# A hybrid decoder layer: the first weight casts are asked for after the first input rows, and VectorE awaits two constant tables later

## The edit

Two things change. GpSimd's queue waits for the four row blocks between the load of `cst` and the first cast. VectorE waits for `cst` and `cstf` no longer ahead of its first branch step, but in its HGRN2 part, ahead of the first scan that reads `cstf`. Everything else, SyncE's order with the stores of the kept pieces included, is as it was.

```diff
         def pool(e):
             e.dma_start(out=cst[:], in_=cst_d).then_inc(*land("cst"))
+            for i in range(4):
+                e.wait_ge(*on(f"xfirst{i}"))
             for p in range(NX):
                 w = 8 * X_COLS[p][1]
                 e.dma_start(out=first[p][:, 0:w], in_=wx[p, :, 0:w]).then_inc(*land(f"first{p}", 0, p))
@@ dve_hgrn
             cmask = chunk_mask(g)
             for s in range(12):
                 yield 1.5
+            e.wait_ge(*on("cst"))
+            e.wait_ge(*on("cstf"))
             for j in range(5):
@@ dve
-            for name in ("zero", "gmix", "cst", "cstf"):
+            for name in ("zero", "gmix"):
                 e.wait_ge(*on(name))
```

## The program it belongs to

```python
h = _rmsnorm(x, norm_mix_g)
u = jnp.einsum('btd,dc->btc', h, w_in)       # columns: 2048 for HGRN2, 1792 for RWKV-7, 2048 gates
o_a, s_a_new = _hgrn2_branch(u_a, lb, hgrn_norm_w, s_a)
o_b, s_b_new = _rwkv7_branch(u_b, u_b_prev, s_b, mu_shift, ...)
y_a = o_a.astype(x.dtype) @ w_a_out
y_b = o_b.astype(x.dtype) @ w_b_out
x = x + (gate_a * y_a + gate_b * y_b) @ w_out
h2 = _rmsnorm(x, norm_mlp_g)
x = x + jnp.square(jax.nn.relu(h2 @ w_up)) @ w_down
y = _rmsnorm(x, norm_final_g)
```

## Baseline

| | before |
|---|---|
| median time, us | 1905.18 |
| profiled execution: time / span of its slowest core, us | 1914.58 / 1912.9 |
| spans of the eight cores, us | 1891.4 to 1912.9 |
| PE busy, us (share) | 1507.1 (79%) |
| DVE busy, us (share) | 849.1 (44%) |
| ACT busy, us (share) | 737.1 (39%) |
| DMA, MB (mean GB/s) | 243.52 (127) |

### One profiled run, no edit

How to read it: one execution, slowest core, us unless ns; L and a number is a source line. 1 busy time by engine, 2 the same in 40 slices (tenths; PEclk the granted TensorE clock), 3 DMA queues, 4 the chain that set the end, 5 groups by cost and what they waited for, 6 DMA issues and landing times.

```text
span 1912.9 us, 33519 instructions; the slowest of 8 cores (1891.4 to 1912.9 us)
## 1 busy us (share of the span) xinstructions
PE 1507.1 (79%) x13424; PEld 733.9 (38%) x13424; DVE 849.1 (44%) x1517; ACT 737.1 (39%) x1344; POOL 68.1 (4%) x112
## 2 busy tenths in 40 slices
PE   0775768989789889897899798978997854889945
PEld 0332652443344424432454244334542322454432
DVE  1257334264834352558443525474444245434231
ACT  1544444264524343545243425452333233421221
POOL 1000000000000010000000000000001001000000
PEclk9866557987999989978999899799997876799967
DMA  9924004893658543313232543131222847113387
GB/s 203 213 83 110 2 4 112 187 221 92 168 96 190 148 182 121 130 56 107 68 103 76 183 121 110 66 110 68 90 79 89 252 164 193 45 62 117 120 287 263
DMA packets 41605, 243.52 MB, mean 127 GB/s; under 512 B 4720, under 2 KB 5104, under 8 KB 22128
## 3 DMA queue, kind: packets, MB, share of 16 engines
q1 hardware_dynamic: 21024, 138.12, 21.1%
q0 software_dynamic: 15824, 71.80, 18.3%
q10 hardware_dynamic: 4608, 31.46, 5.0%
HBM read 227.49 MB, written 48.44 MB: 144 GB/s over the span
## 4 chain that ended last, share of the span: by engine, by line
PE 61%; DVE 16%; ACT 9%; DMA 8%; issue 6%; SPq 0%; ACTq 0%; DVEq 0%; POOL 0%; POOLq 0%
PE ps L1037 13%; PE ps L1025 10%; PE ps L993 9%; PE ps L601 5%; PE ps L714 4%; DMA sb_yring<-wbf 3%; PE ps L1004 2%; DMA sb_cstf<-cstf 2%; PE ps L802 1%; PE ps L693 1%; PE ps L790 1%; PE ps L682 1%; PE ps L878 1%; DVE sb_arx L1536 1%; PE ps L867 1%
## 5 line engine op out<-in xcount | busy, mean ns | idle before, releaser
L1025 PE MATMUL ps<-sb_hT,sb_yring 128*128 128x512 bf16 (+1 forms) x1280 | 271.9, 367 | 10.3 <-DMA sb_yring<-wbf 7.4
L1037 PE MATMUL ps<-sb_yring,sb_ary 128*128 128x512 bf16 (+1 forms) x1088 | 264.3, 391 | 11.2 <-DMA sb_yring<-wbf 5.8
L1662 DVE TENSOR_TENSOR sb_ary<-sb_ary 128x512 bf16<-128x512 f32 (+1 forms) x160 | 95.0, 596 | 162.7 <-ACT sb_ary L1342 162.1
L993 PE MATMUL ps<-sb_hT,sb_yring 128*128 128x512 bf16 (+1 forms) x640 | 145.7, 378 | 20.0 <-DMA sb_yring<-wbf 9.6
L1025 PEld LDWEIGHTS ps<-sb_hT,sb_yring 128*128 128x128 bf16 x1280 | 108.7, 105 | 137.0 <-issue 49.5
L1342 ACT ACTIVATE sb_ary<-ps 128x512 f32<-128x512 f32 (+1 forms) x160 | 83.1, 522 | 190.1 <-PE ps L1025 189.0
L1037 PEld LDWEIGHTS ps<-sb_yring,sb_ary 128*128 128x128 bf16 (+1 forms) x1088 | 101.5, 100 | 131.8 <-issue 32.4
L1637 DVE SCALAR_TENSOR_TENSOR sb_ary<-sb_ary,ps 128x512 f32<-128x512 f32 (+1 forms) x80 | 47.4, 594 | 227.1 <-PE ps L993 198.3
L1669 DVE TENSOR_TENSOR sb_ary<-sb_ary,ps 128x512 f32<-128x512 f32 (+1 forms) x68 | 46.7, 687 | 149.2 <-PE ps L1037 149.1
L714 PE MATMUL ps<-sb_hT,sb_xring 128*128 128x512 bf16 (+1 forms) x448 | 93.5, 368 | 21.2 <-DVE sb_arx L1466 11.8
L601 PE MATMUL ps<-sb_hT,sb_xring 128*128 128x512 bf16 (+1 forms) x448 | 93.2, 359 | 15.0 <-DMA sh_s<-sb_arx 7.2
(11 more groups left out here) (277 smaller groups left out, 2336.0 us busy)
## 6 DMA issues: line engine op xcount, KB each, us to landing
sb_yring<-wbf SPq DMA_DIRECT2D x72, 1024.0 KB, 6.1
sb_xring<-wbfx ACTq DMA_DIRECT2D x28, 1024.0 KB, 6.8
sb_yring<-wbf SPq DMA_DIRECT2D x32, 768.0 KB, 6.2
sb_yring<-wy POOLq DMA_DIRECT2D x18, 1024.0 KB, 13.1
wbf<-sb_yring SPq DMA_DIRECT2D x18, 1024.0 KB, 7.7
sb_ary<-xp POOLq DMA_DIRECT2D x16, 512.0 KB, 8.9
y_p<-sb_ary POOLq DMA_DIRECT2D x16, 512.0 KB, 4.8
sb_yring<-wy POOLq DMA_DIRECT2D x8, 768.0 KB, 11.7
```

The source lines that it names most:

```text
L993: m = e.matmul(p, w(at, k), rhs, start=k == 0, stop=k == ng - 1)
L1025: m = e.matmul(p, wu[:, k, (fb % 4) * 128:(fb % 4 + 1) * 128], h[:, k, 0:n], start=k == 0, stop=k == 7)
L1037: m = e.matmul(p, Y.aT[:, k, i * 128:i * 128 + r], wd[k // 8][:, k % 8, :], start=k == 0, stop=k == 15)
L1662: e.tensor_tensor(Y.aT[:, s % 16, 0:n], rl, rl, ALU.mult)._wait_ge(*on("rl", b, s)).then_inc(*inc("aT", b, s))
```

## On the chip

Run time went down by 1.1%.

| | before | after |
|---|---|---|
| median time, us | 1904.45 (4 runs) | 1883.04 (4 runs) |
| ratio after / before, 95% interval | | 0.9887 [0.9868, 0.9907] |
| profiled execution: time / span of its slowest core, us | 1914.58 / 1912.9 | 1879.66 / 1878.0 |
| PE / DVE / ACT busy, us | 1507.1 / 849.1 / 737.1 | 1472.7 / 849.2 / 738.1 |
| DMA, MB (mean GB/s) | 243.52 (127) | 243.52 (130) |

The kernel is faster by 1.1%, 21.4 us between the medians. The work is the same: the bytes, VectorE's time and ScalarE's time agree.

What follows compares the result with a forecast made beforehand. The prediction took the start as bound by transfers, and through them by the first norm. TensorE done with four pieces at about 62 us instead of 83.9 gains 22: 1905.2 - 22 = 1883 us, between 1873 and 1893.

Steps and rivals of the forecast that it cites:

- The mechanism: At the kernel's start, the rows pass first and cstf leaves VectorE's way; norm done at about 23 us instead of 51.
- two waits of VectorE: Before VectorE's first scaling: last row block (squared 37.28 us, factors by 38.9) and cstf (landed 38.1 us after issue), almost level.
- When the rows land: First norm's input: 2.0 MB of rows with 0.7 MB of gain and constants, last row block at 11 to 15 us.
- some 200 GB/s: Transfer rate assumed for rows, gain and constants at the start, giving about 13 us.
- What the weights give back: First projection: first piece lands at about 24 us, fourth at about 54; TensorE done at about 62 instead of 83.9.
- The 10 us for a piece: Weight casts at the start: about 10 us for a full piece, from stores going out between 18.8 and 87.7 us.
- Whether it reaches the end: Second projection, begun at about 123 us: its pieces would still be early, so the 22 us reach the end.
- The strongest way to the other side: At the start: DMA engines half idle, pieces 12 us late, gaps cost TensorE's clock; end at about 1912 us.

## Looking back

### Why the prediction was right

The forecast was 1883 us from 1905, a gain of 22; measured were 1883.04 and 21.4. The mechanism was right. That the two times agree to a tenth of a microsecond is luck: several terms were off by 1 to 4 us and in part made up for one another, the saving near 160 us was 20.0 us in the mean of the cores and not 22, and the end shows 1.4 us more than that, which is not explained.

**The main cause.** The weight casts no longer run beside the input rows, so the first norm, and with it TensorE's first work, comes earlier. With the casts asked for at 2.3 us the last row block was squared at 37.28 us; with the casts behind the rows, at 15.17. Making GpSimd wait for the rows and changing nothing else gave a ratio of 0.9886 [0.9869, 0.9903], the whole of the change's 0.9887. By the Trainium skill, page "DMA: Bandwidth & Descriptors", section "Queues, rings and completion order", each DMA engine goes round-robin, a packet at a time, between the queue rows that have work. The trace agrees that the two queues share the engines: beside the casts the last two 512 KB row blocks were squared 8.1 and 7.8 us after the one before (at 21.41, 29.52 and 37.28 us), and without them 1.5 and 1.4 us (at 12.24, 13.77 and 15.17 us). That the turns go by packets no run here shows.

**What bounded the start before.** The forecast named two waits of VectorE as nearly level, for the last row block, squared at 37.3 us, and for the constant table cstf, which landed shortly before 43.67. That was right: with only VectorE's waits moved, its start fell back to the rows, at 38.7 us, and the kernel took 0.9966 [0.9950, 0.9982], 4.9 us at the start and about 6.5 at the end. With the rows in front, cstf came at 17 us, and where VectorE waited for it made no difference (ratio 0.9886 with its waits left in place, 0.9887 with them moved). So the two edits do not add up: 6 us alone for the second, nothing on top of the first.

**When the rows land.** Put at 11 to 15 us, the last row block was squared at 15.17 us, the late end. The norm was to be done at about 23 us and was done at 24.0. The forecast had 2.7 MB pass at some 200 GB/s. The half-microsecond slices of the trace add up to about 3.2 MB by 15.0 us, since a part of the tables asked for behind the rows travelled along, at a mean of about 245 GB/s from 2.0 us on: two misses that nearly cancel.

**What the weights give back.** The forecast took the first weight piece at 24 us, the fourth at 54, and TensorE done with four at 62 instead of 83.9, 22 us earlier. Measured on the slowest core: 27.8, 53.7 and 63.4, 20.5 us earlier. The first piece was 4 us later than forecast: the request came at 15.7 us, not 13, and the piece 12.1 us behind it, not 11. The fourth was right, since the three pieces after the first took 25.9 us and not 30. (The 10 us for a piece was itself rounded down: 68.9 us for six and a half pieces are 10.6 us each, by which the fourth would have been put at 56.) And TensorE took 9.5 us for the fourth, where 8 were counted.

Before the change the fourth piece had landed at 42.7 us, ahead of the norm, and TensorE waited for none. Casting later moved it to 53.7 us, and TensorE waited 4.95 us for the first piece and 2.48 us for the fourth. Over the eight cores VectorE gained 26.7 us, TensorE's start 23.5 and its fourth piece 20.6: the 6.1 us between are the price of casting later. That it is the delivery of the pieces that sets this was shown from both sides. With the stores of the kept copies held back until the fourth piece had landed, that piece came at 45.5 us, TensorE waited for no piece but the first and was done with four 3.3 us earlier than in the changed kernel (58.7 against 61.9 us, means of the same four cores); the ratio was 0.9858 [0.9835, 0.9881]. With the casts released after one row block, the norm came 10.5 us later than in the change, TensorE waited for no piece, and only 2.8 us of it were left at the first RWKV-7 transposes, near 160 us (0.9897 [0.9882, 0.9912]).

**Whether it reaches the end.** The forecast let the saving through unchanged, as the pieces of the second projection would still be early. They were: the last of the eight landed at 93.1 us, and TensorE took up the second projection at 103.7 us and, on the slowest core, waited for no piece. At 160 us the saving was 20.0 us in the mean of the cores, and 21.4 us at the end; over the five kernels tried, what was saved by then and what was saved at the end differ by at most 2.6 us.

**The strongest way to the other side.** It had DMA engines half idle until the first cast, and a clock lowered by the gaps in TensorE's work, with an end at 1912 us. The engines were not idle: in the first 20 us they moved 237 GB/s where it had been 166. Of the clock a small part was seen. Four of the eight cores, the slowest among them with a granted clock of 0.60 from 54 to 58 us, took 9.1 to 9.5 us for the fourth piece, where the others took 7.85, which makes 0.8 us in the mean of the eight; whether the wait just before brought it is open. The two slow stretches that follow had granted clocks of 0.69 and 0.59 where it had been 0.64 and 0.59.

Open is why the ends show up to 2.6 us more than what was saved by 180 us; no run isolates it from the measurement's own spread.

### What to carry to other kernels

At the start of a kernel, ask what the first compute step needs and let it land before bulk prefetches are asked for, even those that compute will need next: here 2.7 MB of rows, gain and constants shared the engines with 8 casts, the last row block came 22 us late, and the eight weight pieces landed only 4 to 11 us later for having waited. Two waits that end within a few microseconds of each other are to be counted once, not added. Once the norm is early, the next bound is at hand: look which transfer releases TensorE afterwards, and what shares the DMA engines with it without being needed yet, here the stores of the kept copies, worth about 4 us more at the mark of 160 us (the intervals of the two ratios overlap). The weights that did not limit the kernel before the change may limit it after.

### What the runs showed of the hardware

In the bytes that the profile counts, loads without a cast went faster than the mix with casts. The first 20 us of the changed kernel in 40 slices of half a microsecond (DMA's busy tenths, then GB/s), with the rows, the gain and the tables alone in flight until 15.7 us:

```profile
DMA  0000298904999999899989999999899899999999
GB/s 0 0 0 0 53 76 57 66 8 164 367 270 255 233 203 211 229 303 314 320 213 320 410 311 303 361 314 358 298 368 338 297 371 356 355 344 377 246 246 164
```

From 10.5 to 18.5 us the slices lie between 297 and 410 GB/s. The casts are asked for from 15.7 us on, and the last three slices, from 18.5 us on, fall to 246 and 164; from 20 to 40 us the mean was 193 at a share of 1.00. The queues of the same kernel over its first 120 us (packets, MB, share of the 16 engines) tell the two kinds apart; q0 carries what GpSimd asks for, nearly all of it casts, q1 what SyncE asks for, rows and tables and, for the larger part, the stores of the kept pieces:

```profile
q0 software_dynamic: 1872, 9.92, 55.2%
q1 hardware_dynamic: 2592, 13.86, 33.0%
```

A MB on q0 took 5.6% of the engines' time in the window, a MB on q1 2.4%, 2.3 times less. A cast piece is counted with the 1024 KB that it writes, though it reads 2048 KB of f32. That would fit the factor, but whether it is the reading that costs the time was not tried; the two queues also differ in the engine that issues them, and q1 holds stores. It fits as well that the rows in front took so little from the weights: the request for the casts came 13.5 us later, and the eighth piece landed 5.4 us later.
